# Width of the instructions that split expert weights: two of 1024 columns or one of 2048

**Profile.** The page is one execution under the profiler, slowest core; times in us unless marked ns, Lnnn a source line. Parts: engine busy times, 40 slices in busy tenths (PEclk is TensorE's granted clock), DMA queues, the critical chain, the costliest instruction groups (busy, mean ns, idle before and its releaser), DMA issues.

```text
span 1562.9 us, 22819 instructions
## 1 busy us (share of the span) xinstructions
PE 1470.9 (94%) x8037; PEld 1242.1 (79%) x8037; DVE 1220.3 (78%) x1457; ACT 1029.8 (66%) x1313; POOL 26.0 (2%) x39
## 2 busy tenths in 40 slices
PE   6888999988899799999999999999999999999995
PEld 5778999977667688788788878878878878887884
DVE  5775455457663798898898889889889889889885
ACT  4574555334453677777777777777778777776774
POOL 0300000000110000000000000000000000000000
PEclk9999999998998799999999999999999999999998
DMA  5443556652311399999989989989999998998990
GB/s 155 135 129 114 183 166 188 191 169 95 137 62 48 120 367 370 340 334 364 368 303 370 368 297 370 368 304 369 367 326 345 361 369 304 369 368 305 364 358 29
DMA packets 208700, 416.06 MB, mean 266 GB/s; under 512 B 7565, under 2 KB 63482, under 8 KB 208650
## 3 DMA queue, kind: packets, MB, share of 16 engines
q1 hardware_dynamic: 207264, 414.67, 74.6%
q10 hardware_dynamic: 1386, 0.74, 0.2%
HBM read 414.33 MB, written 1.05 MB: 266 GB/s over the span
## 4 chain that ended last, share of the span: by engine, by line
PE 87%; DVE 7%; ACT 3%; issue 2%; DMA 1%; DVEq 0%; SPq 0%; ACTq 0%
PE bank L677 20%; PE bank L679 20%; PE bank L678 20%; PE bank L398 6%; PE bank L399 6%; PE bank L400 6%; PE bank L612 1%; PE bank L593 1%; DVE w_lo L378 1%; PE bank L435 1%; PE bank L1531 1%; ACT w_hi L370 1%; DVE rstd L449 1%; PE bank L1515 1%; PE bank L1516 1%
## 5 line engine op out<-in xcount | busy, mean ns | idle before, releaser
L576 DVE TENSOR_TENSOR m_lo<-m_raw,m_hi 128x1024 fp32r<-128x1024 f32 x672 | 790.7, 1221 | 109.6 <-ACT m_hi L570 109.4
L570 ACT ACTIVATE m_hi<-m_raw 128x1024 fp32r<-128x1024 f32 x672 | 674.2, 1053 | 229.9 <-PE bank L679 229.9
L677 PE MATMUL bank<-m_hi,xe_hi 128*128 128x512 f32 x896 | 358.9, 401 | 2.1 <-DVE xe_lo L736 2.0
L679 PE MATMUL bank<-m_hi,xe_lo 128*128 128x512 f32 x896 | 354.2, 395 | 0.0
L678 PE MATMUL bank<-m_lo,xe_hi 128*128 128x512 f32 x896 | 353.9, 395 | 0.0
L398 PE MATMUL bank<-a_hi,w_hi 128*128 128x272 f32 (+1 forms) x632 | 186.8, 296 | 22.1 <-DVE a_lo L461 12.1
L677 PEld LDWEIGHTS bank<-m_hi,xe_hi 128*128 128x128 f32 x896 | 169.1, 189 | 42.1 <-issue 4.5
L679 PEld LDWEIGHTS bank<-m_hi,xe_lo 128*128 128x128 f32 x896 | 168.8, 188 | 39.9
L678 PEld LDWEIGHTS bank<-m_lo,xe_hi 128*128 128x128 f32 x896 | 169.2, 189 | 37.9
L378 DVE TENSOR_TENSOR w_lo<-raw,w_hi 128x1024 fp32r<-128x1024 f32 (+5 forms) x115 | 136.3, 1226 | 75.7 <-ACT w_hi L370 74.2
L370 ACT ACTIVATE w_hi<-raw 128x1024 fp32r<-128x1024 f32 (+5 forms) x115 | 115.6, 1055 | 114.7 <-PE bank L400 114.7
(11 more groups left out here) (230 smaller groups left out, 1399.8 us busy)
## 6 DMA issues: line engine op xcount, KB each, us to landing
m_raw<-in_moe_w SPq DMA_DIRECT2D x336, 1024.0 KB, 5.3
raw<-in_ffn_w SPq DMA_DIRECT2D x22, 1024.0 KB, 5.3
raw<-in_ffn_w SPq DMA_DIRECT2D x8, 1408.0 KB, 6.6
raw<-in_rnn_w_in SPq DMA_DIRECT2D x8, 1024.0 KB, 5.8
raw<-in_rnn_w_out SPq DMA_DIRECT2D x4, 1024.0 KB, 5.2
raw<-in_attn_w_out SPq DMA_DIRECT2D x4, 1024.0 KB, 5.3
raw<-in_q_w_up SPq DMA_DIRECT2D x4, 576.0 KB, 5.6
raw<-in_kv_w_up SPq DMA_DIRECT2D x4, 512.0 KB, 4.4
```

The lines of the kernel that those rows point to most:

```text
L570: act.activation(m_hi[:, u % SPLIT, cols], m_raw[:, u % RAW, cols], ACT.Copy).then_inc(S("m_hi_ready"), 1)
L576: dve.tensor_tensor(m_lo[:, u % SPLIT, cols], m_raw[:, u % RAW, cols], m_hi[:, u % SPLIT, cols].bitcast(F32), ALU.subtract).then_inc(S("m_ ...
L677: pe.matmul(o, xh, wh, start=first, stop=False)
L679: return pe.matmul(o, xl, wh, start=False, stop=last)
```

**Old kernel.**

| | us |
|---|---|
| median of 3 runs | 1567.44 (1561.9 to 1569.41) |
| profiled execution, its own time | 1564.78 |
| its span in the trace | 1562.9 |
| TensorE matmul busy | 1470.9 (94%) |
| TensorE weight load busy | 1242.1 (79%) |
| VectorE busy | 1220.3 (78%) |
| ScalarE busy | 1029.8 (66%) |
| mean HBM rate over the span | 266 GB/s |

**Reference program.**

```python
def swiglu(h, w1, w3, w2):
    return (jax.nn.silu(h @ w1) * (h @ w3)) @ w2

# moe_swiglu: w1, w3 are 1024 x 3584 and w2 is 3584 x 1024 for each expert
for e in range(N_EXPERTS):
    y = swiglu(h, w1[e], w3[e], w2[e]).astype(jnp.float32)
    out = out + dense_gate[..., e:e + 1] * y
```

**Modification.** A unit is rounded by one ScalarE instruction of 2048 columns and its low part taken by one VectorE instruction of 2048 columns. Each of the two adds one to its semaphore per unit, where two halves added one each. TensorE waits once per unit for `m_lo_ready`, and the loads of raw weights count units in place of halves.

```diff
         def moe_load_run(sp, m, expert, first=0):
             for u in range(first, UNITS):
-                sp.wait_ge(S("m_lo_ready"), m * (2 * UNITS) + 2 * (u - RAW + 1))
+                sp.wait_ge(S("m_lo_ready"), m * UNITS + (u - RAW + 1))
                 moe_load(sp, expert, u)
-        HALF_UNITS = [slice(0, UNIT // 2), slice(UNIT // 2, UNIT)]
         def moe_hi(act, m, u):
...
             act.wait_ge(S("m_used"), m * UNITS + (u + 1))
-            for cols in HALF_UNITS:
-                act.activation(m_hi[:, u % SPLIT, cols], m_raw[:, u % RAW, cols],
-                               ACT.Copy).then_inc(S("m_hi_ready"), 1)
+            act.activation(m_hi[:, u % SPLIT, :], m_raw[:, u % RAW, :], ACT.Copy).then_inc(S("m_hi_ready"), 1)
         def moe_lo(dve, m, u):
-            for n, cols in enumerate(HALF_UNITS):
-                dve.wait_ge(S("m_hi_ready"), m * (2 * UNITS) + (2 * u + n + 1))
-                dve.tensor_tensor(m_lo[:, u % SPLIT, cols], m_raw[:, u % RAW, cols],
-                                  m_hi[:, u % SPLIT, cols].bitcast(F32), ALU.subtract).then_inc(S("m_lo_ready"), 1)
+            dve.wait_ge(S("m_hi_ready"), m * UNITS + (u + 1))
+            dve.tensor_tensor(m_lo[:, u % SPLIT, :], m_raw[:, u % RAW, :], m_hi[:, u % SPLIT, :].bitcast(F32),
+                              ALU.subtract).then_inc(S("m_lo_ready"), 1)
...
+                pe.wait_ge(S("m_lo_ready"), m * UNITS + (u + 1))
                 for kk in range(n):
-                    if kk % (n // 2) == 0:
-                        pe.wait_ge(S("m_lo_ready"), m * (2 * UNITS) + (2 * u + kk // (n // 2) + 1))
```

**Forecast.** The prediction took TensorE to bound the mixture, with ordinary units unaffected; eight experts at 0.86 us gave 1567.4 + 6.9 = 1574.3 us. It predicted 1574.5 us, range 1568 to 1581.

**Outcome.** Slower: a run takes 1.1% more time than it did.

| | before | after |
|---|---|---|
| median, us (5 runs each) | 1568.15 (1561.9 to 1569.95) | 1582.48 (1580.96 to 1590.77) |
| ratio | | 1.0111, 95% interval 1.0084 to 1.0139 |
| profiled execution, span, us | 1562.9 | 1589.0 |
| its mean granted TensorE clock | 0.975 | 0.964 |

The kernel became slower by about 1.1%. The profiled execution is the longest of the five (1590.77 us, the others 1580.96 to 1582.9 us at a clock of 0.970 to 0.971). Its span is 26.1 us above that of before, more than the medians' 14.3 us; so its trace shows the size of each event, while the number of events in a usual execution has to be read with care.

A forecast was written before the change was run, and what follows sets the result against it.

The forecast's parts named there:

- Ordinary units do not matter: Mixture's steady run: TensorE bounds; slots freed 5.6 us ahead hide a unit ready 0.86 us later; saved instructions bring nothing.
- The raw weights cause no wait: Raw-weight slots come free 0.86 us later, but transfers are issued seven units ahead, so no wait was expected.
- The gated activations' low part comes 0.86 us later: Each expert's end: this low part stands behind unit 41's subtraction on VectorE; TensorE's existing 1.01 us wait grows by 0.86 us.
- Eight experts at 0.86 us give 6.9 us: Expert ends: everything behind the low part shifts without slack, taking 1567.4 us to 1574.3 us, 0.44% more.
- VectorE delaying the gating product ahead of the last transposes: Worse case: VectorE, later at each unit, costs another 0.3 us or so per expert, near 1577 us.
- The other side: Strongest way to not slower: wide instructions save several tenths per unit, subtraction ends as early as now, time stays 1567 us.

**Why the prediction was wrong.**

The main cause: two units at each expert's end, 41 and the next expert's unit 1, have VectorE work behind them that TensorE waits for, and taken whole they end 0.8 us later. TensorE then idles 0.8 us more ahead of unit 40, at eight ends, and 0.65 us more ahead of the scatter (the matmuls that put the expert's scaled output back into its tokens' rows), at seven: about 11 us together. Behind some of the longer gaps its clock also falls to 1.2 GHz, which costs 1.5 us each time. With those two units alone put back in halves the ratio was 1.0020 (0.9998 to 1.0042); with those two alone made whole in the kernel before it was 1.0154 (1.0121 to 1.0186). The change measured 1.0111.

- **Ordinary units do not matter.** That TensorE bounds them, and would not notice a unit ready 0.86 us later, held exactly: five whole steps took 85.83 us with 382 matmuls before and after. The saved instructions took 2.2 us off VectorE and 2.6 us off ScalarE there and brought nothing.
- **The raw weights cause no wait.** Held: TensorE waits for no transfer in the mixture.
- **The gated activations' low part comes 0.86 us later.** Held, slightly over-sized: VectorE's whole instruction begins 1.94 us after ScalarE's and takes 2.29 us, where the prediction had about 2.0 and 2.3 us, and TensorE's wait grew from 1.01 to 1.80 us, 0.79 us at eight ends, 6.3 us in all.
- **"Eight experts at 0.86 us give 6.9 us", as the whole sum.** This step failed: it had one term of three. The prediction followed unit 41 and took everything behind it as a plain shift. The first missing term is the same delay a second time in each expert: the scaled output stands on VectorE behind the next expert's unit 1, whose rounding starts when unit 40's slot comes free. It started 3.37 us after that rounding began and now starts 4.16 us after; before, TensorE's gather of the next expert's tokens covered that, and now the scatter waits 0.65 us at seven ends, 4.5 us that the prediction did not have. With six extra matmuls in the gap ahead of unit 40, which keep the clock up and leave both waits for the data, the kernel took 1578.76 us, 12.0 us more than the 1566.81 us of the kernel before beside it, where the prediction had 6.9 us.
- **The second missing term is the clock.** The prediction took nothing for what a longer gap does to the work behind it. In the profiled execution of the change the clock fell at all eight ends. With only unit 1 put back in halves (gap 1.8 us) it fell at four of eight, and with only units 1 and 41 whole (gap 1.9 us) at six of eight. A fall costs 1.5 us: in the trace with unit 1 in halves, the stretch from the transposes in an expert's last full step to the next expert's first takes 43.1 us with it and 41.6 us without. Behind a gap of 1.0 or 1.25 us, or with the gap filled, the clock stayed at 1.00. From the first expert's unit 40 to the last one's the traces have 887.2 us before, 898.7 us with the gap filled and 908.6 us in the change. How many falls a usual execution has is not seen, as only the profiled one has a trace: the medians' 14.3 us less 10.9 us of waits leave 3.4 us, and against the kernel with the filled gap it is 3.7 us. That would be two or three falls, but executions differ by as much on their way to the first expert's end, which the change leaves alone (4.4 us between two traces of variants that differ in unit 41 alone). The mean clock agrees that there are fewer than eight: 0.970 to 0.971 in the other four executions, 0.964 in the profiled one.
- **VectorE delaying the gating product ahead of the last transposes** was given as the worse case. It did not occur: the transposes of each step stand 17.2 us apart in both traces, and the last ones of an expert 8.8 us behind those before them.
- **The other side**, wide instructions that save several tenths per unit and so end as early as now, did not occur: ScalarE's pair of 2.01 us became 1.92 us and VectorE's of 2.36 us became 2.29 us.

On splitting work, the Trainium skill, page Perfetto Trace Analysis, section Optimizing Scalar/DVE Operations, says: "If Scalar/Vector aren't saturated, but are causing bubbles on other engines, breaking up instructions may allow work to be completed sooner." This case's runs agree, and give it a size: with only units 1 and 41 in halves, 16 of 336, the ratio went from 1.0111 to 1.0020. On the clock, the Trainium skill, page TensorE: Matmul & The Clock Gate, Part 1: The HAM clock gate, says that the clock is set by how busy TensorE has lately been. The six extra matmuls agree: same wait for the data, same wide instructions, and the clock in that stretch 1.00 in place of 0.83.

**What to carry to other kernels.**

When two engines work on a tile one behind the other, one wide instruction in place of two halves turns overlap into sequence: here 0.8 us more until the tile is ready, for 0.1 us saved on each engine. In a steady pipeline with slack that is free; look at every place where the order of an engine puts something urgent behind such a tile, and count them all, not just the one where the trace already shows a wait, since a place with no wait may have less slack than the delay (the scatter had about 0.14 us of it, the 0.79 us of delay less the 0.65 us of wait). Then ask what a longer gap does to TensorE's clock, and check it by the number of matmuls in a window and the clock column, since busy time stays the same.

**What the runs showed of the hardware.**

- A gap of 1.8 us with no matmul, in a stretch where TensorE was otherwise busy without a break, was enough for the granted clock to fall to the slow level for about 3 us (matmuls of 512 columns 0.43 us apart and not 0.23), but not each time: 8 of 8, 4 of 8 and 6 of 8 ends in three kernels with gaps of 1.8 to 1.9 us. What decides at which end it falls was not tried. Behind the 24 gaps of 1.0 to 1.25 us in three other traces it stayed at 1.00 for more than 8 us.
- A little useless work may pay: with six extra matmuls, whose result nobody reads, in the gap ahead of unit 40 the changed kernel was 3.7 us shorter by the medians (1578.76 against 1582.48 us; the intervals of the two ratios overlap, so the gain in time is not certain, while the held clock is plain in the trace).
- The spacing of the transposes has two values in every kernel, before and after, 17.17 and 17.23 us, constant within an expert and changing from one to the next; that is some 0.4 us per expert. It has nothing to do with the change: three of eight experts have the longer one both before and after it. In the variants it is five to seven of eight, so up to 1.6 us of their times is this. What chooses between them was not tried.
